# Zero-padded queries for the absorbing products, moved class products and merged P.V products in a hybrid decoder layer

## The chip, the cores and the metric

The kernel runs on the 8 cores of one Trainium2 chip. Each core computes 64 of the 512 tokens (its own query rows) and reads all weights itself; there is no communication between the cores. The metric is the device time in microseconds of the slowest core, as the median of several executions.

## What is computed

One layer of a decoder (DEPTH 1, 512 tokens, width 1024, everything fp32). One input projection feeds three groups of heads side by side: sparse attention with compressed keys, selected blocks and a window (6 heads), dilated attention (6 heads in three groups with steps 1, 4 and 16), and a gated linear recurrence (4 heads). Their outputs are joined in one output projection; then come a squared-ReLU MLP and a gated embedding. Cut to the parts that the change touches:

```python
def _dilated(q, k, v, slopes):            # DIL_PAIRS = ((128, 1), (512, 4), (2048, 16)), 2 heads each
    for qg, kg, vg, sg, w, d in groups:
        dist = jnp.arange(w // d + 1) * d
        pos = t[:, None] - dist[None, :]
        s = jnp.einsum('bhqd,bhqjd->bhqj', qi, ki) - sg[None, :, None, None] * dist
        p, lse = _softmax_masked(s, pos >= 0)
        outs.append(jnp.einsum('bhqj,bhqjd->bhqd', p, vi))
    alpha = jax.nn.softmax(jnp.stack(lses), axis=0)       # the three groups weighed against each other

# sparse attention, per block of queries (n_slc = 8 and SLC_TOPN = 8, WIN = 512: every causal key is in)
o_c = einsum(softmax(q . k_cmp - slope * |t - centre|), v_cmp)
o_s = einsum(softmax(q . k_sel - slope * dist), v_sel)
o_w = einsum(softmax(q . k_win - slope * rel), v_win)
o = g0 * o_c + g1 * o_s + g2 * o_w
```

## The kernel before

Each engine has one hand-written list of instructions, and semaphores tie the lists together; nothing is reordered by a scheduler. SyncE loads the weights as panels of 1 MB into a ring of 22 buffers, in one fixed order, each as soon as its buffer is free. TensorE's list has these stages: the forget gates and compression inputs, the recurrence, the compression MLP (`cmp_job`, line 1130), then the part that is changed, from the absorbing products to the end of the attention (about 82 to 137 us), then the output projection (line 1340, `half_columns`), the MLP (line 1444) and the gate (line 1493).

The names in the changed part:

- **Absorbing products** (`absorb(g)`, line 1214, g = 0 and 1 for the dilated groups with steps 4 and 16). Instead of keys, the queries are multiplied with the key weights (panel `P_DK`), one tile of 128 input columns at a time (8 tiles `n`). The two heads of a group are two products that each contract 64 rows; the queries stand by class (token number modulo 4) in `QT[:, 3:5]`. The result lies in banks 0 and 1 (g = 0) or 2 and 3 (g = 1), one bank per head, and `absorbed(g)` copies it into `AQ`, ScalarE one bank (line 539) and VectorE the other (line 835), each into columns with gaps.
- **Class products** (`class_scores(n)`, n = 0 to 7, line 1224): `AQ` times the input `XS`, class by class; all eight accumulate into bank 7. `whole_x(n)` (VectorE, line 809) makes `XS` for it in four buffers, so `whole_x(n)` for n of 4 and more waits until `class_scores(n - 4)` is done.
- **Scores** of the sparse attention (`scores(u)`, lines 1178 and 1179, two units u at a time), their minimum on VectorE (`score`), their exponential on ScalarE (`prob`), the weighing by sum and gate on VectorE (`weigh`), the transpose on TensorE (`turn`, line 1194) and its copy to `PT` (`turned`, raises `t_ev`).
- **Split products** (`three`, lines 973 to 975): an fp32 product as three products of a rounded part and a rest. `rows_job(P_D0, ...)` makes the keys and values of the group with step 1 (two halves), `value_tiles` all other values. ScalarE (`hi`, line 416) and VectorE (`lo`, line 660) split each such panel beforehand.
- **Compressed attention**: line 1237 (turning the MLP's rows), lines 1248 and 1252 (second layer, semaphore `c2_mm`), line 1265 (compressed scores, `cs_mm`), then a chain of five small VectorE operations (lines 878 to 882) and an exponential (line 576).
- **Scaling** (`scaled`, line 665): `DK0` and `DVT`, keys and values of the group with step 1. TensorE transposes `DVT` at lines 1291 and 1292, and ScalarE's copies of that (lines 579 and 580, `val_ev`) release bank 1 for value tile 3.
- **P.V** (`add_values(u)`, line 1204): for each of six units (three groups g, two kinds b: selected and window) 4 x 2 products of 64 columns into bank 7; the compressed part (line 1363) comes before the last unit. Line 1371 is the dilated P.V in bank 1, and lines 601 and 603 copy both to `MIX`.
- `QD` holds the queries of the dilated group with step 1 by class, head 0 and head 1 in separate columns and the other half of the rows zero; line 1301 is its product.

## Time and profile before

| | us |
|---|---|
| median of 3 runs (lowest, highest) | 225.16 (225.13, 225.58) |
| the profiled execution | 222.94 |
| its span on the slowest core (all cores 219.4 to 221.2) | 221.2 |
| TensorE busy in it | 216.2 (98%) |
| VectorE, ScalarE, GpSimd busy | 94.4, 80.1, 2.9 |
| read from HBM | 64.94 MB |

The profile is that of core 7, the slowest. Its span runs from the first to the last instruction; the rest of the profiled time lies around it. Times in the rows are microseconds from the start of the span. A busy TensorE is not one at its peak, since matmuls are pipelined. "PE" is TensorE's matmul, "DVE" VectorE, "ACT" ScalarE.

### The profile page before, as it was taken

What the parts mean: (1) busy time and instruction counts of PE and PEld (TensorE: products, weight loads), DVE (VectorE), ACT (ScalarE), POOL (GpSimd) and SP (SyncE); (2) the same over time, 40 slices, a digit from 0 to 9 for tenths busy, and PEclk for the clock granted to TensorE, in tenths of its full rate; (3) what the DMA queues carried; (4) which work ended last, traced back from release to release, by engine and by line L of the source; (5) the groups of instructions that cost most, each with busy time, mean ns of one, the idle gap of its engine ahead of it and who ended that gap; (6) DMA issues with size and microseconds to landing.
All of it is one profiled execution on the core that took longest, in us unless ns stands there. A gap on an engine that the chain in (4) does not pass through costs nothing.

```text
span 221.2 us, 3989 instructions; the slowest of 8 cores (219.4 to 221.2 us)
## 1 busy us (share of the span) xinstructions
PE 216.2 (98%) x1715; PEld 143.1 (65%) x1715; DVE 94.4 (43%) x193; ACT 80.1 (36%) x135; POOL 2.9 (1%) x15
## 2 busy tenths in 40 slices
PE   8999999999999999999999999999999999999994
PEld 8888777996987768976686867353333333333594
DVE  1699248999499955674754030040010010000233
ACT  4589098966150374531234242310011011000142
POOL 2000000000020000000000000000000000000000
PEclk9988898999899999999999999999889889999999
DMA  6999999999997099999999999999999999998001
GB/s 131 308 330 313 335 341 342 338 334 354 327 347 231 30 280 287 345 335 345 373 338 311 326 347 339 345 342 356 348 345 338 338 344 341 356 326 311 9 3 47
DMA packets 11393, 65.45 MB, mean 296 GB/s; under 512 B 1648, under 2 KB 2800, under 8 KB 3952
## 3 DMA queue, kind: packets, MB, share of 16 engines
q1 hardware_dynamic: 11232, 65.20, 87.7%
q8 instruction: 13, 0.21, 0.6%
q14 instruction: 4, 0.03, 0.1%
q10 hardware_dynamic: 144, 0.00, 0.0%
HBM read 64.94 MB, written 0.26 MB: 295 GB/s over the span
## 4 chain that ended last, share of the span: by engine, by line
PE 96%; DVE 2%; issue 0%; ACT 0%; POOL 0%; POOLq 0%
PE bank L1340 17%; PE bank L1444 14%; PE bank L973 10%; PE bank L975 9%; PE bank L974 9%; PE bank L1041 5%; PE bank L1005 5%; PE bank L1493 3%; PE bank L1130 3%; PE bank L1024 3%; PE bank L1390 2%; PE bank L1214 2%; PE bank L1178 1%; PE bank L1204 1%; PE bank L1194 1%; PE bank L1224 1%
## 5 line engine op out<-in xcount | busy, mean ns | idle before, releaser
L973 PE MATMUL bank<-WX 128*128 128x512 f32 (+2 forms) x112 | 41.4, 370 | 0.0
L975 PE MATMUL bank<-WX 128*128 128x512 f32 (+2 forms) x112 | 39.0, 348 | 0.0
L974 PE MATMUL bank<-WX 128*128 128x512 f32 (+2 forms) x112 | 39.0, 348 | 0.0
L1340 PE MATMUL bank<-arena 128*64 128x512 f32 x136 | 31.1, 606 | 0.0
L973 PEld LDWEIGHTS bank<-WX 128*128 128x128 f32 x112 | 21.7, 193 | 4.1 <-issue 1.9
L975 PEld LDWEIGHTS bank<-WX 128*128 128x128 f32 x112 | 21.6, 193 | 2.7
L974 PEld LDWEIGHTS bank<-WX 128*128 128x128 f32 x112 | 21.7, 194 | 2.3 <-issue 0.3
L1340 PEld LDWEIGHTS bank<-arena 128*64 128x64 f32 x136 | 9.5, 139 | 17.5 <-issue 17.3
L929 DVE TENSOR_TENSOR arena<-bank,arena 128x256 f32<-128x256 f32 x2 | 0.8, 424 | 40.9 <-ACT arena L611 40.9
L1444 PE MATMUL bank<-late,arena 128*64 128x512 f32 x64 | 16.6, 666 | 0.0
L1444 PE MATMUL bank<-arena 128*64 128x512 f32 x64 | 15.4, 629 | 0.0
L1041 PE MATMUL bank<-WX 128*128 128x512 f32 x48 | 12.1, 414 | 0.0
L1444 PEld LDWEIGHTS bank<-late,arena 128*64 128x64 f32 x64 | 5.0, 151 | 10.2 <-issue 10.1
L950 DVE TENSOR_SCALAR arena<-bank,arena 128x512 f32<-128x512 f32 x2 | 1.5, 751 | 23.6 <-PE bank L1444 23.6
L660 DVE TENSOR_TENSOR WX<-arena,WX 128x2048 fp32r<-128x2048 f32 x5 | 11.4, 2284 | 0.0
L1041 PEld LDWEIGHTS bank<-WX 128*128 128x128 f32 x48 | 9.7, 203 | 1.9
L611 ACT ACTIVATE arena<-bank 128x512 f32<-128x512 f32 x2 | 1.2, 598 | 26.4 <-PE bank L1340 26.4
L1005 PE MATMUL bank<-arena 128*64 128x256 f32 (+1 forms) x96 | 10.5, 377 | 0.0
L416 ACT ACTIVATE WX<-arena 128x2048 fp32r<-128x2048 f32 x5 | 9.6, 1912 | 1.6 <-DMA arena<-wst 1.6
L1444 PEld LDWEIGHTS bank<-arena 128*64 128x64 f32 x64 | 4.5, 142 | 8.0 <-issue 7.9
L1005 PEld LDWEIGHTS bank<-arena 128*64 128x64 f32 x96 | 6.7, 147 | 3.7 <-issue 0.4
L809 DVE TENSOR_TENSOR arena<-WX 128x512 f32<-128x512 f32 x8 | 8.3, 1080 | 0.0
(232 smaller groups left out, 290.8 us busy)
## 6 DMA issues: line engine op xcount, KB each, us to landing
arena<-wst SPq DMA_DIRECT2D x42, 1024.0 KB, 16.9
late<-wst SPq DMA_DIRECT2D x14, 1024.0 KB, 12.7
arena<-twos_in SPq DMA_DIRECT2D x2, 1024.0 KB, 12.4
arena<-ones_in SPq DMA_DIRECT2D x3, 512.0 KB, 7.1
arena<-ctab SPq DMA_DIRECT2D x1, 528.0 KB, 16.1
arena<-first SPq DMA_DIRECT2D x2, 256.0 KB, 3.2
arena<-gpost SPq DMA_DIRECT2D x2, 256.0 KB, 8.0
arena<-xo SPq DMA_DIRECT2D x1, 256.0 KB, 11.0
```

What stands on the lines that cost most here:

```text
L416: nc.scalar.activation(whole(0, n), raw(n), ACT.Copy).then_inc(S["hi_done"], 1)
L660: V2.tensor_tensor(whole(1, n), raw(n), whole(0, n).bitcast(fp32), ALU.subtract).then_inc(S["lo_done"], 1)
L809: V2.tensor_tensor(XS[n % XBUF].rearrange("p (r j) -> p r j", r=4), Xhi[:, n, :].bitcast(fp32).rearrange("p (j r) -> p r j", r=4), Xlo[:, ...
L973: mm(dst, a[0], b[0], start=start, stop=False)
L974: mm(dst, a[0], b[1], start=False, stop=False)
L975: return mm(dst, a[1], b[0], start=False, stop=stop)
L1005: ins = mm(dst[r, 0:w], X2[:, k, :], ring[slot_of[n]][:, k * w:(k + 1) * w], start=(k < 2), stop=(k >= KT - 2))
L1024: mm(bank[5][:, 0:P], ones, ones, start=True, stop=True)
L1041: ins = mm(bank[6 * n + j][:, :], both(w, c, c + P), x[:, k, :], start=first, stop=False)
L1130: ins = mm(bank[2 + b][o:o + 2 * NC, 0:HID], CT[b][:, m, :, :].rearrange("p k n -> p (k n)"), ring[slot_of[n + m // 8]][:, (m % 8) * HID:( ...
L1340: ins = mm(dst[half * OWN:(half + 1) * OWN, :], x, cols_of(n, o, o + 512), start=start, stop=stop)
L1444: ins = mm(bank[up_banks[h][b]][half * OWN:(half + 1) * OWN, :], XL[:, k, :], cols_of(n, c, c + 512), start=(i == 0), stop=(i == KT - 1))
```

## The change

The queries of all three dilated groups are now laid out in `QD` (three slices, each with the zero padding, made by six ScalarE copies instead of three), and each absorbing product contracts all 128 rows with 128 moving columns: 8 products per group instead of 16. Their results fill the two banks of a group one after the other, so `absorbed` copies whole banks without gaps. Both groups are multiplied one after the other, and the copies of both follow each other. `class_scores` 0 and 1 move ahead of the first half of `P_D0`, and 2 and 3 ahead of its second half; the `whole_x` calls move with them on VectorE. The six `add_values` become one block of 16 products with 192 columns (three groups at a time), with the compressed part at its end.

```diff
-        HQ, HGT, QD = QT[:, 5:7, :], QT[:, 7:9, :], QT[:, 9:11, :].rearrange("p n t -> p (n t)")
+        HQ, HGT = QT[:, 3:5, :], QT[:, 5:7, :]
+        QD = view(aB + 5440, NG * P).rearrange("p (n c) -> p n c", c=P)
...
             act.wait_ge(S["z_done"], 3)
-            nc.scalar.activation(QT[:, 3:5, :].rearrange("p n (r i) -> p n r i", r=4),
-                                 bank[2][:, 256:384].rearrange("p (n i r) -> p n r i", n=2, r=4), ACT.Copy)
-            for hh in range(2):
-                r = slice(hh * HD, (hh + 1) * HD)
-                ins = nc.scalar.activation(QD[r, :].rearrange("p (r h i) -> p h r i", r=4, h=2)[:, hh],
-                                           bank[2][r, 192:256].rearrange("p (i r) -> p r i", r=4), ACT.Copy)
+            for n in range(NG):
+                for hh in range(2):
+                    r = slice(hh * HD, (hh + 1) * HD)
+                    ins = nc.scalar.activation(QD[r, n, :].rearrange("p (r h i) -> p h r i", r=4, h=2)[:, hh],
+                                               bank[2][r, 192 + n * OWN:192 + (n + 1) * OWN].rearrange("p (i r) -> p r i", r=4), ACT.Copy)
...
-                nc.scalar.activation(AQ[:, g].rearrange("p k (r h i) -> p h (k r) i", r=4, h=2)[:, 0],
-                                     bank[2 * g][:, :].rearrange("p (x i) -> p x i", i=16), ACT.Copy).then_inc(S["a_act"], 1)
+                nc.scalar.activation(AQ[:, g, 0:4, :].rearrange("p k c -> p (k c)"), bank[2 * g][:, :], ACT.Copy).then_inc(S["a_act"], 1)
 
             absorbed(0)
+            absorbed(1)
             act.wait_ge(S["ch_mm"], 1)
             nc.scalar.activation(CHS.rearrange("p b j n -> p (b j n)"), bank[6][:, 0:8 * NC], ACT.Sigmoid).then_inc(S["ch_sig"], 1)
-            absorbed(1)
...
             absorbed(0)
+            absorbed(1)
             dve.wait_ge(S["ch_sig"], 1)
...
             score(0)
             score(1)
-            absorbed(1)
+            whole_x(4)
+            whole_x(5)
             weigh(0)
             weigh(1)
...
-            act.wait_ge(S["pv_done"], 6)
+            act.wait_ge(S["pv_done"], 1)
...
             def absorb(g):
 
                 for n in range(KT):
-                    for hh in range(2):
-                        r = slice(hh * HD, (hh + 1) * HD)
-                        ins = mm(bank[2 * g + hh][:, n * OWN:(n + 1) * OWN], cols_of(P_DK, g * DM + n * P, g * DM + (n + 1) * P)[r, :],
-                                 QT[r, 3 + g, :], start=(n == 0), stop=(n == KT - 1), skip_group_check=True)
+                    ins = mm(bank[2 * g + n // 4][:, n % 4 * P:(n % 4 + 1) * P], cols_of(P_DK, g * DM + n * P, g * DM + (n + 1) * P),
+                             QD[:, 1 + g, :], start=True, stop=True)
...
             absorb(0).then_inc(S["a_mm"], 1)
+            pe.wait_ge(S["cmp_ev"], 2)
+            absorb(1).then_inc(S["w_used"], 1)
...
             scores(0)
-            absorb(1).then_inc(S["w_used"], 1)
+            pe.wait_ge(S["a_act"], 2)
+            pe.wait_ge(S["a_dve"], 2)
+            class_scores(0)
+            class_scores(1)
...
-            pe.wait_ge(S["a_act"], 2)
-            pe.wait_ge(S["a_dve"], 2)
-            class_scores(0)
-            class_scores(1)
+            class_scores(2)
+            class_scores(3)
             rows_job(P_D0, P, bank[1][:, 0:NEAR], NEAR0).then_inc(S["w_used"], 1)
...
             ins.then_inc(S["cs_mm"], 1)
-            class_scores(2)
-            class_scores(3)
...
-            for u in range(5):
-                add_values(u)
+            pe.wait_ge(S["t_ev"], 6)
+            for b in range(2):
+                for j in range(TT):
+                    for k in range(NKV):
+                        r, c = slice(k * HD, (k + 1) * HD), slice(b * P + k * HD, b * P + (k + 1) * HD)
+                        mm(bank[7][r, 0:NG * OWN].rearrange("p (g t) -> p g t", g=NG), V[:, j, c],
+                           PT[:, b:b + 5:2, j, k * OWN:(k + 1) * OWN], start=(b == 0 and j == 0), stop=False, skip_group_check=True)
...
-            add_values(5)
+            ins.then_inc(S["pv_done"], 1)
```

On TensorE, the absorbing products before (L1214 is `absorb`, L1237 turns the MLP's rows, L1178 and L1179 are scores, L973 the first row of `P_D0`; in brackets the semaphores that a row waits for):

```order
L1214 MATMUL bank<-arena 128x64 [waits row_ev,qd_done,raw_in3]
L1214 MATMUL bank<-arena 128x64 x15
L1237 MATMUL bank<-arena 128x62 [waits row_ev,cmp_ev]
L1237 MATMUL bank<-arena 128x62 x3
L1178 MATMUL bank<-arena 64x512 [waits hgo_ev,rs_hg,row_ev,qt_done]
L1179 MATMUL bank<-arena 64x512
L1178 MATMUL bank<-arena 64x512
L1179 MATMUL bank<-arena 64x512
L1214 MATMUL bank<-arena 128x64 x16
L973 MATMUL bank<-WX 128x192 [waits a_act,lo_done]
```

The same place of the changed kernel, whose lines are numbered anew (L1196 is `absorb`, L1221 turns the MLP's rows, L1174 and L1175 are scores, L1206 is `class_scores`):

```order
L1196 MATMUL bank<-arena 128x128 [waits row_ev,qd_done,raw_in3]
L1196 MATMUL bank<-arena 128x128 x7
L1196 MATMUL bank<-arena 128x128 [waits cmp_ev]
L1196 MATMUL bank<-arena 128x128 x7
L1221 MATMUL bank<-arena 128x62 [waits row_ev,cmp_ev]
L1221 MATMUL bank<-arena 128x62 x3
L1174 MATMUL bank<-arena 64x512 [waits hgo_ev,rs_hg,row_ev,qt_done]
L1175 MATMUL bank<-arena 64x512
L1174 MATMUL bank<-arena 64x512
L1175 MATMUL bank<-arena 64x512
L1206 MATMUL bank<-arena 32x128 [waits whole_set,a_dve,a_act]
L1206 MATMUL bank<-arena 32x128 x7
```

The second group moved ahead of line 1237's products and scores, and the first class products, with the wait for both copies, moved up behind scores.

On VectorE, around the compressed attention before (L872 and L873 raise `c2_ev`, L809 is `whole_x`, here 4 and 5, then 6 and 7; L878 to L882 are the chain on the compressed scores; L665 scales `DK0` and `DVT`; L660 is `lo(P_VB)`):

```order
L862 TENSOR_SCALAR arena<-arena 128x512 [waits dve_seq]
L872 COPY arena<-bank 128x31 [waits z_done,c2_mm]
L873 COPY arena<-bank 31x128
L809 TENSOR_TENSOR arena<-WX 128x512 [waits class_mm] x2
L878 TENSOR_TENSOR arena<-bank,arena 128x96 [waits cs_mm]
L879 TENSOR_REDUCE arena<-arena 128x3 [waits dve_seq]
L880 TENSOR_SCALAR arena<-arena 128x3 [waits dve_seq]
L881 TENSOR_TENSOR arena<-arena 128x96 [waits dve_seq]
L882 TENSOR_TENSOR arena<-arena 128x96 [waits dve_seq]
L809 TENSOR_TENSOR arena<-WX 128x512 [waits class_mm] x2
L665 TENSOR_TENSOR arena<-bank,arena 128x192 [waits half_done]
L665 TENSOR_TENSOR arena<-bank,arena 128x192 [waits w_used]
```

The same place of the changed kernel (L808 is `whole_x` 6 and 7, L664 the scaling):

```order
L861 TENSOR_SCALAR arena<-arena 128x512 [waits dve_seq]
L872 COPY arena<-bank 128x31 [waits z_done,c2_mm]
L873 COPY arena<-bank 31x128
L808 TENSOR_TENSOR arena<-WX 128x512 [waits class_mm] x2
L878 TENSOR_TENSOR arena<-bank,arena 128x96 [waits cs_mm]
L879 TENSOR_REDUCE arena<-arena 128x3 [waits dve_seq]
L880 TENSOR_SCALAR arena<-arena 128x3 [waits dve_seq]
L881 TENSOR_TENSOR arena<-arena 128x96 [waits dve_seq]
L882 TENSOR_TENSOR arena<-arena 128x96 [waits dve_seq]
L664 TENSOR_TENSOR arena<-bank,arena 128x192 [waits half_done]
L664 TENSOR_TENSOR arena<-bank,arena 128x192 [waits w_used]
```

`whole_x` 6 and 7 moved from between the chain and the scaling to ahead of the chain; 4 and 5 moved further up, behind the first two scores.

## Rows read from the trace of the kernel before

**Rows 1.** The page: its first line, and DMA busy tenths in 40 slices.

```profile
span 221.2 us, 3989 instructions; the slowest of 8 cores (219.4 to 221.2 us)
...
DMA  6999999999997099999999999999999999998001
```

**Rows 2.** All waits of TensorE: who waited for whom, us in total, times, longest.

```profile
PE bank L1024 <- POOL arena L378: 1.0, 1, 1.0
PE bank L1291 <- DVE arena L665: 0.9, 1, 0.9
```

**Rows 3.** Windows: stretch, length, busy us per engine, granted clock, DMA share, GB/s.

```profile
82.00:97.00 15.00, 15.00 (x223) 13.30 (x221) 7.75 (x20) 6.05 (x10) 0.00 (x0) 1.00 0.99 322
...
137.00:221.20 84.20, 81.09 (x536) 34.54 (x532) 9.56 (x30) 12.00 (x27) 0.00 (x0) 0.95 0.81 277
```

**Rows 4.** Timeline, TensorE, absorbing products: start, length, line, shape, rows, [idle before].

```profile
82.01 2.00 PE L1214 MATMUL bank<-arena 64*128 64x64 f32 x32
83.94 1.10 PE L1237 MATMUL bank<-arena 128*128 128x62 f32 x8
...
86.00 2.00 PE L1214 MATMUL bank<-arena 64*128 64x64 f32 x32
```

**Rows 5.** Timeline, TensorE, line 1407: all six rows, last five, last three.

```profile
207.66 0.94 PE L1407 MATMUL bank<-arena 128*128 128x128 f32 x6
...
207.88 0.72 PE L1407 MATMUL bank<-arena 128*128 128x128 f32 x5
...
208.10 0.50 PE L1407 MATMUL bank<-arena 128*128 128x128 f32 x3
```

**Rows 6.** Timeline, TensorE, 95 to 101 us, around the transpose of DVT.

```profile
95.43 0.54 PE L1265 MATMUL bank<-arena 64*64 64x32 f32 x12
...
96.91 0.50 PE L973 MATMUL bank<-WX 128*128 128x512 f32 x1
...
98.50 0.64 PE L1224 MATMUL bank<-arena 128*32 128x128 f32 x16
100.01 0.33 PE L1291 MATMUL bank<-arena 128*128 128x128 f32 x1 [0.86 <-DVE arena L665]
...
100.37 0.65 PE L1224 MATMUL bank<-arena 128*32 128x128 f32 x16
100.95 0.50 PE L973 MATMUL bank<-WX 128*128 128x512 f32 x1
```

**Rows 7.** Timeline, VectorE, 88 to 100 us.

```profile
88.04 0.69 DVE L835 COPY arena<-bank 128x512 f32<-128x512 f32 x1
90.81 0.16 DVE L858 RECIPROCAL arena<-arena 128x1 f32<-128x1 f32 x1 [2.07 <-ACT arena L557]
...
96.02 0.26 DVE L878 TENSOR_TENSOR arena<-bank,arena 128x96 f32<-128x96 f32 x1 [1.50 <-PE bank L1265]
...
97.27 2.15 DVE L809 TENSOR_TENSOR arena<-WX 128x512 f32<-128x512 f32 x2
99.33 0.62 DVE L665 TENSOR_TENSOR arena<-bank,arena 128x192 f32<-128x192 f32 x2
```

**Rows 8.** Timeline, ScalarE: after the query copies, and at DVT's copies.

```profile
60.72 0.39 ACT L519 ACTIVATE arena<-bank 128x256 f32<-128x256 f32 x1 [1.12 <-PE bank L1120]
...
97.58 1.90 ACT L416 ACTIVATE WX<-arena 128x2048 fp32r<-128x2048 f32 x1
100.48 0.28 ACT L579 ACTIVATE arena<-bank 128x128 f32<-128x128 f32 x1 [1.00 <-PE bank L1292]
```

**Rows 9.** Timeline, TensorE: compression MLP (256 columns), and the P.V block.

```profile
74.39 3.67 PE L1130 MATMUL bank<-arena 128*62 128x256 f32 x32
...
131.98 2.50 PE L1204 MATMUL bank<-arena 128*64 128x64 f32 x80
134.41 0.56 PE L1363 MATMUL bank<-arena 32*64 32x64 f32 x12
...
135.42 1.63 PE L1371 MATMUL bank<-arena 128*64 128x64 f32 x40
```

More of the change, by code:

```diff
@@ L873, in _ @@
             V2.tensor_copy(vcR[0:NC], bank[6][0:NC, 320:448].rearrange("p (k e) -> p k e", k=NKV)).then_inc(S["c2_ev"], 1)
-            whole_x(4)
-            whole_x(5)
+            whole_x(6)
+            whole_x(7)
             dve.wait_ge(S["cs_mm"], 1)
@@ L1162, in _ @@
             cmp_job(1, P_C1)
-            units = [(g, b) for g in range(NG) for b in range(2)]
             def scores(u):
@@ L1300, in _ @@
             class_scores(7)
-            mm(bank[7][:, 288:288 + NEAR], QD, DK0, start=True, stop=True).then_inc(S["s_mm"], 1)
+            mm(bank[7][:, 288:288 + NEAR], QD[:, 0, :], DK0, start=True, stop=True).then_inc(S["s_mm"], 1)
             value_tiles(1, (0, 1, 2, 3)).then_inc(S["vk_mm"], 1)
```

27 lines of the change are left out of this document (7 added, 20 removed).

## The prediction, written before the result was known

> **What bounds the kernel now.** I first read the page's span and its DMA slices [rows 1], then the list of what TensorE waited for [rows 2], then busy time by stage [rows 3]. TensorE is busy 15.00 of 15.00 us between 82 and 97 us, at a granted clock of 1.00. In the whole execution it waits for another engine twice: 1.0 us at the very start, and 0.9 us at line 1291, for VectorE's line 665. No transfer is among its waits, and the DMA slices are full for 37 of 40 slices of 5.5 us and nearly empty afterwards, so the last weights are in place some 15 us ahead of the end. So this program is as long as TensorE's list of instructions plus that one wait; an engine beside it counts only where TensorE comes to stand behind it. After the changed stages (82 to 137 us) nothing but TensorE's own work follows, so what is saved there should arrive at the end in full.
>
> One reading aid. The trace has two MATMUL rows for each plain fp32 product (32 for 16), and one for a transpose or for each of the three split products. Where the array's tile shape changes between two blocks, the next block starts only some 0.07 us before the last product of the block before has ended, so every such change of shape costs a pipeline's tail.
>
> **The absorbing products.** Before, each of two groups is 16 products of 64 rows (32 rows of the trace): from 82.01 to 83.94, 1.93 us, and 2.00 us from start to end the second time [rows 4], of which 0.07 is overlap, so 1.93 again. Between them lie the eight rows of line 1237 (1.10 us less the overlap: 1.03, to 84.97) and scores. Together 1.93 + 1.03 + 1.93 = 4.89 us. After, each group is 8 products of 128 rows with 128 moving columns, hence 16 rows of the trace, and the two groups and line 1237 follow each other with the same 128x128 shape. That very product stands in the trace at line 1407: six rows take 0.94, the last five 0.72, the last three 0.50 [rows 5]. So one more costs (0.72 - 0.50) / 2 = 0.11 us, and the first interval is 0.22. The eight of line 1237 (128x128 with 62 columns) come to about the same: (1.10 - 0.28) / 7 = 0.117, where 0.28 is what is left of 0.50 after two steps of 0.11. After: 40 x 0.111 = 4.44, plus 0.10 for the slow first step and 0.10 for the tail into scores, 4.64. **Gain 0.25 us**; bounds from 0.117 each throughout (4.88, nothing gained) to 0.35.
>
> That the contraction is no longer packed in two halves costs nothing by these rows: a pair of 64-row products took 1.93 / 16 = 0.12 us, one full-width product of twice the columns 0.11. The Trainium skill speaks against such a step: TensorEngine Tiling (Array Packing), section Theoretical Speedup, gives up to 2x for a small dimension of at most 64 when the array is tiled, so unpacking could double the time of the group; the sum by it is rival 2. The trace does not bear that out for this shape, and the Trainium skill's TensorE: Matmul & The Clock Gate, section LDWEIGHTS, offers a reason: a weight load's time goes by its columns (P / 1.2 ns, 107 ns for 128) and not by its rows.
>
> **Moved class products.** The 8 calls of class_scores keep their rows. Calls 0 and 1 go ahead of the first half of P_D0, and calls 2 and 3 take their former place behind c2. Each block is still entered and left with a change of shape, so I cost the move itself at nothing. The wait for a_act and a_dve (the copies of the absorbed queries out of PSUM) now stands ahead of calls 0 and 1, and behind it are queued all of P_D0 and everything later on TensorE. The second group's copies start about 0.05 us after its products and take 0.69 on VectorE [rows 7] and no longer on ScalarE, while TensorE has 8 x 0.111 of line 1237 and 1.03 of scores (84.97 to 86.00) to do, 1.9 us: about 1.1 us of cover. If it were gone, the copy's 0.7 us would stand bare.
>
> **The wait at line 1291.** This is the large term. Before, VectorE ran the sums for whole_x 6 and 7 (97.27, 2.15 us for both) after the compressed-score chain and ahead of the scaling of DK0 and DVT (99.33, 0.62 us) [rows 7]; TensorE's transpose of DVT starts at 100.01 where the block before it (98.50, class_scores 4) would have let it go after 0.58, as the same block does from 100.37 to 100.95 [rows 6]. 100.01 - 98.50 - 0.58 = 0.93 us lost. After, whole_x 6 and 7 stand ahead of that chain. The new race starts where the products of line 1265 end (95.43 + 0.54 = 95.97, in the old times). VectorE: starts 0.05 later, 1.25 for the chain (96.02 to 97.27), 0.62 for the two scalings, 0.06 to reach TensorE: DVT is there 1.98 us after that end. TensorE: line 1265's block lasts 0.47 to the next start, so it is 0.07 ahead of the end; then value tiles as from 96.91 to 98.50, 1.59, and class_scores 4, 0.58: it arrives 2.10 us after. So the wait goes, with only 0.12 us to spare. VectorE must be free by then: it has the 2.15 us of whole_x 6 and 7 more to do ahead of the chain, and before it stood idle for 2.07 us ahead of the first weighing and for 1.50 us right ahead of the chain [rows 7], 3.6 us in all. **Gain 0.93 us**, bounds 0.6 (the race lost by 0.3) to 0.93.
>
> What is late next is the release of bank 1, for which value tile 3 waits. ScalarE makes its 1.90 us split of P_VB after the compressed scores' exponential and only then copies DVT's transposes (100.48) [rows 8]. From the same event: the split starts after 97.58 - 95.97 = 1.61, takes 1.90, and two copies of 0.28 at most follow: 4.1 us. TensorE comes there after 2.10, the transposes (100.01 to 100.37: 0.36), class products (0.58), three split products (half of 1.59) and class products again: 4.4. Cover 0.3 us. Later waits are covered by more.
>
> **P.V.** Before: 80 + 12 + 16 rows, from 131.98 to 135.42, 3.44 us [rows 9]. One of the 64-column kind takes 2.50 / 80 = 0.031 with its share of the tail. After: 32 rows with 192 columns, then the 12. Nearest rows: line 1130 with 256 columns in the same paired form, 3.67 / 32 = 0.115 with its tail, which is 0.086 for 192 columns; three times the 64-column one would be 0.094. I take the nearer in form and width, line 1130: 32 x 0.086 = 2.75, less 0.07 overlap, plus 0.49 for the twelve (0.56 less 0.07): 3.17. **Gain 0.2 us** (0.27 rounded down, since the tail does not shrink with the columns); bounds 0 (with 0.094) to 0.35. The new wait for the sixth t_ev costs nothing: ScalarE raises it ahead of the values for which TensorE waited anyway.
>
> **Edits at nothing.** Three more small ScalarE copies for the padded queries, 0.2 us each, lie ahead of a 1.12 us idle stretch [rows 8]. The wider memset runs on an idle GpSimd. Panel P_DK's buffer is free earlier, and the transfers, queued deep, do not mind.
>
> **Sum.** 0.25 + 0.93 + 0.2 = 1.4 us. The profiled execution took 222.94 us (span 221.2), so it would become 221.5 (span 219.8). The timed runs have a median of 225.16, 2.2 us above the profiled one; the stretch between 137 and 221 us has a mean granted clock of 0.95 [rows 3], and such stretches may be longer there. The changed stages ran at 1.00, and I take the same 1.4 us off the median: 223.8 us.
>
> **Rivals.**
> 1. The wait is not removed but changes its place: VectorE falls behind the value tiles (the margin is 0.12 us), or bank 1 comes late (0.3 us). Then half of the 0.93 or more is given back, and the gain is about 0.5: 224.7. For it: both margins are thin. Against: both paths start from the same event.
> 2. Unpacking doubles the group. If each full-width row costs the 0.22 us of the first interval instead of 0.11, 32 of them take 7.0 instead of 3.5, and the kernel is 3.5 - 1.4 = 2.1 us slower: 227.3. It turns slower from 0.155 per row on. That is what the rule from the Trainium skill's TensorEngine Tiling page would make of it. Against: five rows in sequence at 0.11 at line 1407. For: there both operands are the same tile of ones.
> 3. Transfers set the end, and 1.4 us earlier work just waits for weights: 225.2, no change. Against: no wait for a transfer in the trace and 15 us without transfers at the end.
> 4. The granted clock falls in the changed stages or stays low for longer behind them. Were the mean over the 84.2 us behind them 0.92 instead of 0.95 [rows 3], they would take 84.2 x 0.03 / 0.92 = 2.7 us more: 226.5. Nothing in the trace says that it should.
>
> **How the numbers follow.** A measurement of this kernel can tell about 0.2% (0.45 us) from no change. Forecast (gain 0.8 to 2.0) 0.72; rival 1 0.13, of which 0.08 still counts as faster; rival 2 0.06; rival 3 0.05; rival 4 0.04. Faster 0.72 + 0.08 = 0.80; same 0.05 + 0.05 = 0.10; slower 0.06 + 0.04 = 0.10. Range: the sum's bounds (0.6 + 0 + 0 to 0.93 + 0.35 + 0.35) give 223.5 to 224.6; with rival 1 and half a microsecond of drift between executions I state 222.9 to 224.9.
>
> **What would show it.** In the trace after: 40 rows of 128x128 from the first absorbing product to scores in 4.6 us; no idle TensorE ahead of DVT's transpose and none ahead of value tile 3; the P.V block 0.2 us shorter; everything behind it earlier by 1.4 us. Wrong would be rows of 0.2 us in the absorbing products, a wait for line 664 of the changed kernel (the scaling), or a wait for the copies of the absorbed queries.

## The result, and the profile after

The changed kernel takes **221.82 us** (median of 19 runs). The kernel before, timed in the same rounds, takes 223.29 us (19 runs), so the change is worth 1.47 us by the medians; the ratio is 0.9928 with a 95% interval of 0.9906 to 0.9950, and 223.29 x (1 - 0.9928) = 1.6 us [1.1 to 2.1]. The medians are over all runs, while ratios and their intervals, here and below, leave out the runs in which the cores of one die ran over 1% longer than those of the other at a lower clock. The prediction said 1.4 us off, but off a median of 225.16: it named 223.8 us with a range of 222.9 to 224.9, and 221.82 lies below that range. What was removed was sized well; the level from which it was removed was not.

The profiled executions alone would hide the gain: 222.94 us before, 223.18 us after. The view of the cores, first of the kernel after, tells why (columns: core, span, mean granted TensorE clock).

```profile
core 0: 219.2 us, clock 0.961
...
core 2: 221.4 us, clock 0.949
core 3: 221.2 us, clock 0.949
...
core 7: 218.9 us, clock 0.960
```

Of the kernel before, the same view:

```profile
core 0: 220.7 us, clock 0.961
...
core 2: 220.7 us, clock 0.961
...
core 7: 221.2 us, clock 0.959
```

Core 2 sets the time after, and it had a stretch at a low clock that core 2 before had not. Its busy time by stage shows where: from 80 to 96 us the granted clock is 0.82, which falls on the changed part.

```profile
80.00:96.00 16.00, 16.00 (x175) 14.30 (x174) 9.01 (x18) 6.04 (x10) 0.00 (x0) 0.82 1.00 324
```

So cores with the same clock have to be compared: core 0 went from 220.7 to 219.2 us, core 7 from 221.2 to 218.9. The rows that follow are of core 7, the core that the rows of before show too; its changed stages ran at a granted clock of 1.00 in both kernels.

All waits of TensorE in the kernel after, where [rows 2] had two:

```profile
PE bank L1022 <- POOL arena L379: 1.0, 1, 1.0
```

The wait for VectorE's scaling is gone, and no other has taken its place. The timeline of TensorE after (start, length, line, shape, rows):

```profile
81.01 3.84 PE L1196 MATMUL bank<-arena 128*128 128x128 f32 x32
84.68 1.00 PE L1221 MATMUL bank<-arena 128*128 128x62 f32 x8
85.61 0.64 PE L1174 MATMUL bank<-arena 64*64 64x512 f32 x1
...
86.64 1.08 PE L1206 MATMUL bank<-arena 128*32 128x128 f32 x32
87.64 0.36 PE L971 MATMUL bank<-WX 128*128 128x192 f32 x1
...
95.15 0.54 PE L1249 MATMUL bank<-arena 64*64 64x32 f32 x12
...
96.65 0.40 PE L972 MATMUL bank<-WX 128*128 128x512 f32 x1
96.88 0.40 PE L973 MATMUL bank<-WX 128*128 128x512 f32 x1
97.21 0.65 PE L1206 MATMUL bank<-arena 128*32 128x128 f32 x16
97.79 0.33 PE L1273 MATMUL bank<-arena 128*128 128x128 f32 x1
...
98.73 0.50 PE L971 MATMUL bank<-WX 128*128 128x512 f32 x1
99.07 0.40 PE L972 MATMUL bank<-WX 128*128 128x512 f32 x1
...
100.20 0.50 PE L971 MATMUL bank<-WX 128*128 128x512 f32 x1
...
129.79 2.77 PE L1345 MATMUL bank<-arena 128*64 128x192 f32 x32
132.49 0.56 PE L1350 MATMUL bank<-arena 32*64 32x64 f32 x12
132.98 1.68 PE L1358 MATMUL bank<-arena 128*64 128x64 f32 x40
```

Three differences answer to the three terms of the sum. Both absorbing groups and the MLP's rows take 81.01 to 85.61 = 4.60 us, where [rows 4] add up to 4.89: 0.29 us less. The transpose of DVT at 97.79 (line 1291 before, L1273 now) follows its class products after 0.58 with no idle time. P.V takes 129.79 to 132.98 = 3.19 us, where [rows 9] have 3.44: 0.25 less. From the first absorbing product to the dilated P.V it is 51.97 us (132.98 - 81.01) against 53.41 before (135.42 - 82.01, [rows 4, 9]): **1.44 us**, and 0.29 + 0.93 + 0.25 = 1.47. Core 7 as a whole gained 2.3 us, more than that: its first absorbing product also starts 1.0 us earlier (81.01 against 82.01), which no part of the change accounts for, and from the dilated P.V to the end of the span it takes 85.9 us after and 85.8 before. So what the change brings is read from this stretch and not from a core's span.

### The profile page after: what moved, and what is told of

Read it like the earlier page. It is cut to its first block, busy times and chain, and to the rows that moved or that the text cites. A ratio compares the mean times of both kernels' runs of the same rounds, so it can differ in the third digit from the quotient of the medians.

```text
span 221.4 us, 3799 instructions; the slowest of 8 cores (217.7 to 221.4 us)
## 1 busy us (share of the span) xinstructions
PE 217.3 (98%) x1619; PEld 142.8 (64%) x1619; DVE 94.4 (43%) x193; ACT 80.4 (36%) x138; POOL 3.2 (1%) x15
## 4 chain that ended last, share of the span: by engine, by line
PE 98%; DVE 0%; ACT 0%; issue 0%; POOL 0%; POOLq 0%
PE bank L1322 18%; PE bank L1431 14%; PE bank L971 10%; PE bank L973 9%; PE bank L972 9%; PE bank L1039 5%; PE bank L1003 4%; PE bank L1480 3%; PE bank L1128 3%; PE bank L1022 3%; PE bank L1206 2%; PE bank L1196 2%; PE bank L1377 2%; PE bank L1174 1%; PE bank L1190 1%; PE bank L1345 1%
## 5 line engine op out<-in xcount | busy, mean ns | idle before, releaser
L973 PE MATMUL bank<-WX 128*128 128x512 f32 (+2 forms) x112 | 39.3, 351 | 0.0
L1322 PE MATMUL bank<-arena 128*64 128x512 f32 x136 | 32.6, 631 | 0.0
L973 PEld LDWEIGHTS bank<-WX 128*128 128x128 f32 x112 | 21.9, 196 | 2.7
L1431 PE MATMUL bank<-arena 128*64 128x512 f32 x64 | 15.3, 625 | 0.0
L1039 PE MATMUL bank<-WX 128*128 128x512 f32 x48 | 11.2, 391 | 0.0
L1003 PE MATMUL bank<-arena 128*64 128x256 f32 (+1 forms) x96 | 9.7, 358 | 0.0
L808 DVE TENSOR_TENSOR arena<-WX 128x512 f32<-128x512 f32 x8 | 8.2, 1074 | 0.2 <-PE bank L1206 0.2
```

Of the source, the lines that this page charges most:

```text
L808: V2.tensor_tensor(XS[n % XBUF].rearrange("p (r j) -> p r j", r=4), Xhi[:, n, :].bitcast(fp32).rearrange("p (j r) -> p r j", r=4), Xlo[:, ...
L973: return mm(dst, a[1], b[0], start=False, stop=stop)
L1003: ins = mm(dst[r, 0:w], X2[:, k, :], ring[slot_of[n]][:, k * w:(k + 1) * w], start=(k < 2), stop=(k >= KT - 2))
L1039: ins = mm(bank[6 * n + j][:, :], both(w, c, c + P), x[:, k, :], start=first, stop=False)
L1322: ins = mm(dst[half * OWN:(half + 1) * OWN, :], x, cols_of(n, o, o + 512), start=start, stop=stop)
L1431: ins = mm(bank[up_banks[h][b]][half * OWN:(half + 1) * OWN, :], XL[:, k, :], cols_of(n, c, c + 512), start=(i == 0), stop=(i == KT - 1))
```

## The experiments

Three kernels each make one part of the change (e1, e4, e3; the three together are the changed kernel), the others undo, combine or extend parts of it. They ran on other chips than the result. The chip of e7 to e10 granted a clock of 1.00 almost throughout, and the kernel before takes some 216 us there. On the chip of e0 to e3 and e11 it takes as long when all cores have that clock, but in many executions two or more cores ran at a mean clock of 0.87 and it took some 240 us; on the chip of e4 to e6 most cores ran at 0.87 every time. So e4 to e6 and e11 are read from the cores at full clock. "The stretch" below is that from the first absorbing product to the dilated P.V, 53.42 us before and 51.97 after on every core at full clock.

### e0: the kernel before, unchanged

> The kernel before, unchanged, once more. The prediction took its level from three executions with a median of 225.16 us; the later median of 19 is 223.29. Theory: executions differ by one more stretch of lower granted clock (in the changed kernel's profiled execution it lasted 15 us on cores 2 and 3), so times fall in two groups, near 222.8 with a mean clock of 0.96 on the slowest core and near 225 with about 0.95, and the three were of the second group. Rival: the level drifts evenly between sessions, and times lie anywhere between 222.6 and 225.6 without the clock telling them apart. The ratio to the kernel before should be 1.000 either way.

The ratio to itself is 0.9991 [0.9959, 1.0023], and the runs with all cores near a clock of 1.00 take 215.7 to 216.6 us. Neither group of the theory, nor the drift of its rival, occurs on this chip, so this run can't decide between them. But it is the same program that had 225.16 us in three runs and 223.29 in nineteen: the level belongs to the chip and its clock, and a difference or a ratio carries over where a median does not.

### e2: the scalings alone moved

On VectorE, against the kernel before:

```diff
-            whole_x(6)
-            whole_x(7)
             scaled((S["half_done"], 4), DK0, bank[0][:, 0:NEAR], R[:, NEAR0:SEQ])
             scaled((S["w_used"], P_D0 + 1), DVT, bank[1][:, 0:NEAR], R[:, NEAR0:SEQ])
+            whole_x(6)
+            whole_x(7)
```

> The kernel before with one edit: on VectorE the two scalings that make DK0 and DVT stand ahead of whole_x 6 and 7 instead of behind them. Theory: the 0.93 us wait of TensorE at the transpose of DVT is VectorE's order alone; DVT is ready some 2.1 us earlier, TensorE passes without waiting, and everything behind it comes 0.93 us earlier: ratio 0.996, about 222.4 against 223.3. Rival (the wait moves): TensorE then waits for whole_x 6 ahead of the seventh class product, or for the copies that release bank 1, and half or more of the 0.93 is given back: ratio 0.998 or above.

Ratio 0.9967 [0.9955, 0.9979], 0.7 us of 216; the wait is gone and the stretch is 52.51 us, 0.91 shorter. The wait at line 1291 was VectorE's order and nothing else: no product had to move on TensorE to be rid of it.

### e4: the order alone, absorbing products still packed

On TensorE, against the kernel before (ScalarE and VectorE follow as in the change):

```diff
             absorb(0).then_inc(S["a_mm"], 1)
+            pe.wait_ge(S["cmp_ev"], 2)
+            absorb(1).then_inc(S["w_used"], 1)
...
             scores(0)
-            absorb(1).then_inc(S["w_used"], 1)
+            pe.wait_ge(S["a_act"], 2)
+            pe.wait_ge(S["a_dve"], 2)
+            class_scores(0)
+            class_scores(1)
```

> The kernel before with the order of the change alone: both absorbing groups together, class products 0 and 1 behind scores, 2 and 3 ahead of the second half of P_D0, whole_x 6 and 7 ahead of the compressed-score chain. The absorbing products stay packed (64 rows each), P.V stays in six blocks. Theory: the wait at the transpose of DVT goes (0.93 us) and one or two changes of tile shape with it (0.2 us): 1.1 us, ratio 0.995. If the packed form is the better one once the groups stand together, the stretch from the first absorbing product to scores is shorter here than the 4.6 us of the changed kernel: 64 rows at 0.056 and 8 at 0.112 with two tails, 4.8 us, so I expect it 0.2 us longer. Rival (the order helps only through the full-width shape): the wait stays above 0.5 us.

On cores 4 and 5 no wait, and the stretch is 52.37 us, 1.05 shorter; absorbing products to scores 4.75 us. (Class products 2 and 3 move here too, which the excerpt leaves out.) So the order brings the 0.93 of the wait and 0.12 more: with both packed groups side by side a change of tile shape is gone. The absorbing products' 0.29 us can't be shared out between the order and the padded form: the order alone brings 0.14 of it (4.75 against 4.89), the padded form alone, in e1 below, the whole 0.29. Both save changes of shape between the same blocks, and in the changed kernel the second of the two finds less left to save.

### e3: the merged P.V alone

```diff
-            for u in range(5):
-                add_values(u)
+            pe.wait_ge(S["t_ev"], 6)
+            for b in range(2):
+                for j in range(TT):
+                    for k in range(NKV):
...
-            add_values(5)
+            ins.then_inc(S["pv_done"], 1)
```

> The kernel before with the merged P.V block alone. Theory: the stretch from the first P.V row to the first dilated one shrinks from 3.44 to 3.2 us, since the streamed columns stay the same (96 x 64 and 32 x 192) and only the small cost per instruction falls: 0.24 us, ratio 0.999. Rival (a fixed cost of each instruction that the pairs do not hide): 64 rows fewer at 25 ns or more, 1.6 us, ratio 0.993.

P.V 3.19 us instead of 3.44, the stretch 53.20. The ratio, 0.9983 [0.9942, 1.0024], can't tell 0.25 us from nothing; the rows can.

### e1: the padded absorbing products alone

```diff
-                    for hh in range(2):
-                        r = slice(hh * HD, (hh + 1) * HD)
-                        ins = mm(bank[2 * g + hh][:, n * OWN:(n + 1) * OWN], cols_of(P_DK, g * DM + n * P, g * DM + (n + 1) * P)[r, :],
-                                 QT[r, 3 + g, :], start=(n == 0), stop=(n == KT - 1), skip_group_check=True)
+                    ins = mm(bank[2 * g + n // 4][:, n % 4 * P:(n % 4 + 1) * P], cols_of(P_DK, g * DM + n * P, g * DM + (n + 1) * P),
+                             QD[:, 1 + g, :], start=True, stop=True)
```

The queries in `QD` and the copies of `absorbed` are as in the change.

> The kernel before with the padded full-width absorbing products alone; all orders stay, and the six P.V blocks too. Theory: a full-width row costs 0.115 us with real operands, so each group takes 15 x 0.115 + 0.30 = 2.0 us against 1.93 before, and since the groups stay apart, no change of shape between them and the MLP's turn is saved on the second one; nothing is gained or lost on the path, within 0.2 us (ratio 0.999 to 1.001). Rival (unpacking doubles the group): 2 x 16 rows at 0.22 us, 3.5 us longer, ratio 1.015. The wait of 0.9 us at the transpose of DVT stays in both.

**All expectations fell.** The ratio is 1.0237 [1.0219, 1.0255]: some 5 us slower. The view of the cores:

```profile
core 0: 219.1 us, clock 0.983
core 1: 212.7 us, clock 0.999
...
core 3: 218.4 us, clock 0.992
...
core 7: 218.3 us, clock 0.990
```

On five cores the stretch is 53.13 us, 0.29 shorter, where the expectation had nothing gained. Cores 0, 3 and 7 span 5 to 6 us more than these, and not at the absorbing products. The timeline of TensorE on core 0, some 50 us behind them:

```profile
128.38 2.50 PE L1202 MATMUL bank<-arena 128*64 128x64 f32 x80
130.81 0.56 PE L1359 MATMUL bank<-arena 32*64 32x64 f32 x12
131.30 0.45 PE L1202 MATMUL bank<-arena 128*64 128x64 f32 x7
134.30 0.80 PE L1202 MATMUL bank<-arena 128*64 128x64 f32 x9 [2.55 <-issue]
```

In the middle of a block of like products, after 80 + 12 + 7 rows of P.V, TensorE stands idle for 2.55 us (3.39 and 3.37 on the other two cores), and the releaser is "issue": it waited for nothing that the profile shows. What the trace does show is in the DMA view: packets of the instruction queue, 16 KB each. Of core 0, between 131 and 133 us:

```profile
q8 instruction: 1, 0.02, 2.8%
```

By the packet records this packet starts at 132.0 to 132.1 us on the three cores with the stall, and at 125.5 to 127.7 us on the five without. In the kernel before (e0) it starts at 119.0 to 120.5 on all eight. That made a theory for the next runs: TensorE ran out of instructions.

### e7 and e8: who exposes the late packet

e7 is the changed kernel with P.V as before; e8 is the kernel before with padded absorbing products and merged P.V.

The edit of e7, against the changed kernel:

```diff
-            pe.wait_ge(S["t_ev"], 6)
-            for b in range(2):
-                for j in range(TT):
-                    for k in range(NKV):
...
+            for u in range(5):
+                add_values(u)
```

> The change without its third part: padded absorbing products and the new order, with P.V left as 80 + 12 + 16 small products. By the sum of the parts alone (order -1.05, padded form -0.14) it is 1.2 us faster than the kernel before: ratio 0.9945, no idle TensorE between 128 and 137 us. By the supply theory (in the padded kernel alone, the three cores that stood idle for 2.55 to 3.39 us inside the P.V block are the ones whose 16 KB packet of the instruction queue started at 132 us instead of 125.5 to 127.7, and that block uses up its many short products before the packet is there) this kernel has the same late packet and the same P.V rows, so on at least one core it stands idle for 2 to 3.5 us inside the P.V block and loses some 1.5 us more to a halved granted clock behind it: ratio 1.010 to 1.020, slower than before.

> Padded absorbing products and merged P.V, with the order as before. If the stall of the padded kernel comes from the supply of instructions to the long row of short P.V products, the merged block (44 rows instead of 108) lives through a late packet: no idle time in P.V on any core, -0.29 - 0.25 = 0.5 us faster than before, ratio 0.9975, although some cores may again show the packet at 132 us or later. If the padded products themselves bring the stall, whatever P.V looks like, it stays at a ratio of 1.02 with idle time of 2.5 to 3.4 us near 132 us.

e7: ratio **1.0191** [1.0150, 1.0233], 220.5 us against 215.9. The changed kernel without its smallest part is slower than the kernel before. Cores 4 and 5 stall in the profiled execution. TensorE on core 4:

```profile
127.08 2.50 PE L1202 MATMUL bank<-arena 128*64 128x64 f32 x80
...
130.00 0.45 PE L1202 MATMUL bank<-arena 128*64 128x64 f32 x7
132.98 0.70 PE L1202 MATMUL bank<-arena 128*64 128x64 f32 x9 [2.53 <-issue]
```

The same place to the row, 80 + 12 + 7. e8: ratio 0.9988 [0.9959, 1.0017] and no stall on any core; the stretch is 52.9 us, 0.5 shorter, as both parts by their rows. Its packet comes late all the same: on seven of eight cores 3.5 to 4.6 us after P.V has begun. TensorE on core 0 of e8, where it starts at 131.8 us:

```profile
127.48 2.77 PE L1345 MATMUL bank<-arena 128*64 128x192 f32 x32
130.19 0.56 PE L1350 MATMUL bank<-arena 32*64 32x64 f32 x12
130.68 1.68 PE L1358 MATMUL bank<-arena 128*64 128x64 f32 x40
132.19 4.03 PE L1322 MATMUL bank<-arena 128*64 128x512 f32 x18
```

No gap: 44 rows use up the list more slowly than 108. The stall goes with the unmerged P.V and not with the padded products alone. That it never occurs with the merged P.V is not shown: in one of e8's ten runs a single core is 3 to 4 us longer than the rest (216.6 us at a clock of 0.992), as a stalled core is, but the kernel before has such a run as well (217.1 us at 0.991), and no trace of either was kept.

e7 also prices what follows a stall. Core 4 spans 217.9 us, core 5 214.6, the six others 211.9 to 212.6, though both idled 2.53 us. Busy time by stage on core 4 (the third number from the end is the granted clock):

```profile
130.00:133.00 3.00, 0.47 (x13) 0.33 (x10) 0.00 (x0) 0.00 (x0) 0.00 (x0) 0.87 1.01 341
133.00:136.00 3.00, 3.00 (x50) 2.77 (x51) 0.00 (x0) 0.33 (x1) 0.00 (x0) 0.50 0.98 341
136.00:139.00 3.00, 3.00 (x12) 0.94 (x12) 0.00 (x0) 1.82 (x3) 0.00 (x0) 0.50 1.04 347
```

and on core 5:

```profile
130.00:133.00 3.00, 0.52 (x15) 0.45 (x14) 0.00 (x0) 0.02 (x1) 0.00 (x0) 1.00 0.95 325
133.00:136.00 3.00, 3.00 (x48) 1.79 (x48) 0.00 (x0) 1.85 (x3) 0.00 (x0) 1.00 1.02 358
```

On core 4 the granted clock fell to 0.50 (1.2 GHz) after the idle time, on core 5 it stayed at 1.00. From the dilated P.V to the end core 4 takes 84.42 us, core 5 81.84 as a core without a stall, and P.V with its gap took core 4 another 0.2 us longer. By the stretch, core 5 takes 54.97 us where the cores without a stall take 52.22 (one of them 52.57, see e11). So the stall itself costs 2.75 us, of which 2.53 is idle time, and the clock behind it some 2.8 more where it falls.

### e11: the same number of instructions taken away elsewhere

The padding takes 32 rows and as many weight loads out of TensorE's list. So this kernel leaves the products packed and P.V unmerged and takes just as many away elsewhere.

In class_scores of the kernel before:

```diff
-                for g in range(2):
+                for g in range(1 if n in (0, 1, 5, 6) else 2):
```

> The kernel before, with packed absorbing products and unmerged P.V, but with the second group's class products of calls 0, 1, 5 and 6 left out: 16 products, 32 rows of the trace and as many weight loads, just as many as the padding takes out of TensorE's list. So part of the class scores is missing from the output. A half call is 8 rows of about 0.031, so by the rows alone it is 4 x 0.25 = 1.0 us faster, ratio 0.9953, with no idle TensorE in P.V. If the stall in P.V hangs on how many instructions stand ahead of it in TensorE's list (and not on the padded products themselves), the 16 KB packet that starts near 120 us before now starts between 124 and 132 us, and on at least one core TensorE stands idle for 2 to 3.5 us inside P.V: ratio 1.010 to 1.020, slower although it does less.

In four of the six executions, and in all of the kernel before beside them, two or more cores ran at a clock of 0.87, so no ratio is given; the profiled one took 219.08 us with all cores near 1.00. The stall is back, without any padded product. TensorE on core 2, the slowest (217.3 us):

```profile
127.41 2.50 PE L1204 MATMUL bank<-arena 128*64 128x64 f32 x80
...
130.33 0.45 PE L1204 MATMUL bank<-arena 128*64 128x64 f32 x7
133.57 0.50 PE L1204 MATMUL bank<-arena 128*64 128x64 f32 x9 [2.80 <-issue]
```

Again after 80 + 12 + 7 rows. Core 0 stalls too (2.25 us); the six others do not and span 212.2 to 214.0. In e1, e7 and e11 together 7 of 24 cores stall: those whose packet starts 3.2 to 4.3 us after P.V's first row. On the 17 others it starts 1.2 us after it or earlier. Every stall begins 3.37 us after P.V's first row, and ends 2.3 to 2.5 us after the packet's start. That the length of the list decides is shown by this run, which has no padded product.

The packet records do not name an engine, but counting TensorE's MATMUL rows does tie this packet to TensorE's list. In e0 it starts when TensorE has done 988 to 995 rows, on all eight cores. In e1, e7 and e11 it starts after 992 to 1001 rows on 13 of the 17 cores without a stall and after 1011 to 1043 on the other four, and all seven stalls lie at one place, between rows 1100 and 1101. P.V's first row is the 1034th in the kernel before and the 1002nd with 32 rows fewer ahead of it; so the same place of the list lay some 8 us ahead of P.V in time and now lies at its edge. On core 7 of e7, whose packet starts 1.2 us after P.V's first row, row 1101 comes 0.35 us late: a stall only just missed. From P.V's first row TensorE needs 3.15 us to the start of row 1101 in e1 and e7, but 7.7 us with the merged P.V, and there the latest packet seen (4.6 us) is still in time. That the packet holds row 1101 and what follows fits all these cores and is not read from its contents. Why it starts up to a hundred rows later on some cores than on others stays open.

### e6: whole_x 6 and 7 put back behind the chain

On VectorE, against the changed kernel:

```diff
-            whole_x(6)
-            whole_x(7)
             dve.wait_ge(S["cs_mm"], 1)
...
+            whole_x(6)
+            whole_x(7)
             scaled((S["half_done"], 4), DK0, bank[0][:, 0:NEAR], R[:, NEAR0:SEQ])
```

> The changed kernel with one edit undone: whole_x 6 and 7 stand again between the compressed-score chain and the scaling. Theory: the wait at the transpose of DVT comes back, VectorE needing 2.1 us more after the chain against 0.13 us of cover, so TensorE waits about 1.9 us here (more than before, since it arrives earlier behind the chain without class products 2 and 3 in between): the kernel is 2 us slower than the changed one and 0.4 us slower than the kernel before, ratio 1.002. Rival (the class products' move removed the wait): no wait, ratio 0.993.

The wait is back. TensorE on core 5, at the transpose of DVT:

```profile
96.48 0.47 PE L1273 MATMUL bank<-arena 128*128 128x128 f32 x1 [1.85 <-DVE arena L664]
```

1.85 us is twice the wait of before, since the change took two calls of class products (1.0 us) out of TensorE's way to it. But the stretch is 55.36 us, 1.94 over that of before, not 0.4. Busy time by stage on core 5 shows the rest:

```profile
95.00:97.00 2.00, 0.52 (x2) 0.23 (x2) 2.00 (x4) 0.96 (x1) 0.00 (x0) 0.87 1.03 332
97.00:99.00 2.00, 2.00 (x19) 1.40 (x19) 1.62 (x1) 0.43 (x2) 0.00 (x0) 0.50 0.95 328
```

The idle time is followed by a granted clock of 0.50, and the stretch from DVT's transpose to the product with DK0 takes 5.8 us instead of 4.3. The 0.86 us of idle time in the kernel before [rows 6] had no such price. Nor does the 1.85 us have it every time: in the runs (without one of 253 us) ten of sixteen readings of cores 4 and 5 show a clock of 0.992 and spans of 214.9 to 216.5 us, the other six 1.00 and 213.4 to 214.6, against 213.0 to 214.3 for the kernel before on these cores. So the order on VectorE is a needed half of the change: without it the kernel is some tenths slower than before, as expected, and about 2 us slower where the clock falls.

### e5 and e9: fewer, longer class blocks; e10: the changed kernel again

e5 and e9 are one program, run on two chips; on TensorE, against the changed kernel:

```diff
             class_scores(3)
+            class_scores(4)
+            class_scores(5)
             rows_job(P_D0, P, bank[1][:, 0:NEAR], NEAR0).then_inc(S["w_used"], 1)
...
             value_tiles(0, (0, 1))
-            class_scores(4)
+            class_scores(6)
+            class_scores(7)
...
-            class_scores(5)
+            mm(bank[7][:, 288:288 + NEAR], QD[:, 0, :], DK0, start=True, stop=True).then_inc(S["s_mm"], 1)
             value_tiles(0, (2,))
-            class_scores(6)
```

> The changed kernel with its six blocks of class products made into three: 0 and 1 as they are, 2 to 5 behind c2, 6 and 7 behind the first value tiles; DVT's transposes, DK0's product and the first turn follow that block. Theory: each block alone costs about 0.15 us of tail and another 0.12 to 0.2 us of tail in the products ahead of it, since the tile's shape changes twice; three blocks fewer save 0.8 us, and the waits stay covered (whole_x 6 and 7 end 0.6 us ahead of the compressed scores): ratio 0.989 against the kernel before. Rival (shape changes are free, and only busy time counts): nothing beyond the changed kernel, ratio 0.993. A wait of value tile 3 for bank 1 of up to 0.3 us would show as idle TensorE there.

> The changed kernel with class products 2 to 5 in one block behind c2 and 6 and 7 in one block behind the first two value tiles, timed again. On four undisturbed cores it was 2.48 us ahead of the kernel before between the absorbing products and the dilated P.V. Ratio to the kernel before 0.988 to 0.990, and 1.0 us below the changed kernel in the same rounds; no idle TensorE but at the start.

> The changed kernel itself, beside the kernel before on the same chip. The sum of its parts by the trace is -1.45 us: ratio 0.9933 to 0.9935 whatever the level of this chip (some 216 us at a full granted clock, some 223 with two or three stretches at 0.81). If a late instruction packet also stalled the changed kernel, single cores would show idle time near 130 us and the ratio would come nearer to 1.

e5 showed a stretch of 50.94 us on four cores at full clock, 1.03 less than the changed kernel, and e9's trace has the same 50.94. e9, on the chip with all cores at 1.00: **0.9878** [0.9846, 0.9910], 213.43 us against 215.91; the changed kernel in the same rounds: 0.9951 [0.9925, 0.9977], 214.76 us. So the change's gain is found again on another chip (its interval holds the 0.9933 of the rows), and the merged class blocks beat both kernels. e10's profiled execution shows no stall, though on four of its eight cores the late packet starts about 3.5 us after P.V's first row: the merged P.V keeps the changed kernel from what stopped e7. Why e9 gains: in the timeline of the kernel after, class block 4 takes 0.58 us from start to next start (97.21 to 97.79), half of the double block takes 0.50 (86.64 to 87.64), the row ahead of the block 0.33 instead of 0.23 (96.88 to 97.21, against 96.65 to 96.88), and the first row behind the next one 0.34 (98.73 to 99.07). So by these rows each separate block costs an estimated 0.08 + 0.10 + 0.11 = 0.29 us of changes of shape, and e9 has three of them fewer: 0.87 of the 1.03 us. The remaining 0.16 is not accounted for.

## Why the prediction was wrong, and where it was right

**The level: wrong, and it alone put the time outside the range.** The step reads "I take the same 1.4 us off the median: 223.8 us", with "half a microsecond of drift between executions" in the range. The three runs behind 225.16 were the upper of two groups: of the 19 runs of the kernel before, twelve lie between 222.6 and 223.6, six between 224.0 and 225.6, and one at 236.3. The changed kernel has the same two groups, and there the clocks of the cores are recorded: its runs up to 222.2 us have none of cores 0 to 3 below 0.960, those from 223.1 to 224.4 have two or four of these at 0.947 to 0.949, 2 us longer, as core 2 above. (For the kernel before only the times of its runs are on record, so that its upper group had the same low clock is inferred from this one. The lower groups, twelve runs each, have medians of 223.0 and 221.6: 1.4 us apart.) The profiled run before, 222.94 us, was of the lower group, and the prediction saw it 2.2 us under the median and guessed that "such stretches may be longer there". It then held to the upper group and gave it no width. Off 222.94 the same sum gives 221.5, off 223.29 it gives 221.9; 221.82 was measured. The range had to span both groups. Of the change itself the forecast held: the whole interval of the ratio lies more than 0.2% below 1, the case that had a chance of 0.80.

**Absorbing products: right.** Predicted gain 0.25 (4.64 us), measured 0.29 (4.60). A full-width row cost 3.67 / 32 = 0.115 us rather than 0.111; the eight rows behind them took 0.93 with their tail, where 0.99 was counted. It is the gain of the padded form and of the new order together, which overlap: e1 has 0.29 from the padded form alone, e4 0.14 from the order alone.

**Rival 2, the doubled rows: refuted.** 0.115 us a row, not 0.22. The Trainium skill's TensorEngine Tiling (Array Packing), section Theoretical Speedup, promises up to 2x for packing a dimension of at most 64; here two packed 64-row products took 0.12 us and one padded product with twice the columns 0.115, so the measurement decides against it for this shape. The weight loads took 188 ns for 64 rows (line 1214 before) and 192 ns for 128 rows (line 1196 after), both with 128 columns: the rows hardly count, as the prediction quoted, but its 107 ns is not what these took.

**Class products and their new wait: right.** No wait appears. VectorE's copy of the second group, below, ends at 85.57, and the class products start at 86.64: 1.07 us of cover, 1.1 predicted.

**The wait at line 1291: right, with its margin.** Gain 0.93 predicted, 0.93 found, and e2 gets 0.91 from VectorE alone. VectorE in the kernel after:

```profile
84.88 0.69 DVE L834 COPY arena<-bank 128x512 f32<-128x512 f32 x1 [1.09 <-PE bank L1196]
...
92.49 2.05 DVE L808 TENSOR_TENSOR arena<-WX 128x512 f32<-128x512 f32 x2
95.74 0.26 DVE L878 TENSOR_TENSOR arena<-bank,arena 128x96 f32<-128x96 f32 x1 [1.21 <-PE bank L1249]
...
96.99 0.61 DVE L664 TENSOR_TENSOR arena<-bank,arena 128x192 f32<-128x192 f32 x2
```

whole_x 6 and 7 fit ahead of the chain with 1.21 us to spare. From the end of the compressed scores (95.15 + 0.54 = 95.69) the scaled DVT is there after 96.99 + 0.61 + 0.06 - 95.69 = 1.97 us (1.98 predicted), and TensorE comes after 97.79 - 95.69 = 2.10 (2.10 predicted). The race was won by 0.13 us. e6 shows what losing it by 1.85 us costs: the whole gain, and about 2 us more where the clock falls. Rival 1 was priced without the clock; the 0.86 us wait of the kernel before had no such price, and what a loss by a few tenths would cost is in no run.

**Bank 1: right, with more cover.** ScalarE after:

```profile
97.30 1.90 ACT L417 ACTIVATE WX<-arena 128x2048 fp32r<-128x2048 f32 x1
...
99.25 0.26 ACT L579 ACTIVATE arena<-bank 64x128 f32<-64x128 f32 x1
```

The bank is free at 99.51, and value tile 3 starts at 100.20: 0.6 us of cover (allowing 0.06 for the way) where 0.3 was predicted.

**P.V: the term right, its worth not seen.** 0.2 predicted, 0.25 measured, alone and in the change. That the change kept its gain as a whole is partly luck: this smallest term hid a loss that the prediction did not look for. By e7 (220.51 us) and e10 (214.76) it is worth 5.7 us once the absorbing products are padded, because it keeps a late instruction packet from being felt. The prediction priced TensorE's list as if every instruction were there when its turn came. No rival named the supply of instructions, and neither did the bounds: the padded form had "nothing gained" as its worst end, rival 2 looked for its loss in the rows themselves, and alone it lost 5 us some 50 us behind them.

**Rivals 3 and 4: not what moved the time.** Rival 4's first half did occur in the profiled execution, as a clock of 0.82 from 80 to 96 us on cores 2 and 3, with 2 us of span; six of the 19 runs have such cores. But the kernel before has six of 19 in its upper group too, so no run shows that the change brings it. Behind the changed stages core 7 had a clock of 0.95 from 135 to 219 us, the 0.95 of [rows 3]. Rival 3 did not occur: the DMA slices of the page after still end empty, as in [rows 1]:

```profile
span 221.4 us, 3799 instructions; the slowest of 8 cores (217.7 to 221.4 us)
...
DMA  6999999999996699999999999999999999996001
```

(The prediction counted 37 full slices before; its row has 33 nines, and one empty slice near 75 us. Nothing in the sum rests on that count.) On core 7, what was saved at 97 and 130 us arrived at the end to 0.1 us.

## What to carry to other kernels

Take a predicted difference off a level only when the runs behind that level are known to be of the same clock as the profiled one; otherwise let the range span both levels. On an engine whose in-order list is the bound, a margin of a tenth of a microsecond can be read from the trace by starting both paths at one event, but the price of losing it can include a clock that falls behind the idle time. And the parts of a change are not additive: try each alone and each left out, because one part may hide a cost that another brings, here, as far as the traces show, short products that use up the instruction list faster than it is refilled.

## What the runs showed of the hardware

- **Instructions are a transfer too.** The trace shows 16 KB packets of an instruction queue beside the weights. With 64 instructions fewer ahead of it, one of them started 5 to 12 us later (119.0 to 120.5 us in e0, 125.5 to 132.1 in e1), and where it started over 3 us into a block of 64-column products (0.031 us each) TensorE stood still for 2.25 to 3.39 us with "issue" as the only releaser, always between the same two rows of its list (1100 and 1101).
- **Idle time has a price behind it.** Idle times of 1.85 us (e6) and 2.53 us (e7, core 4) were followed by a granted clock of 0.50 and cost 1.5 and 2.8 us more; 2.53 us on core 5 of e7, 0.86 us in the kernel before, and e6's wait in six of sixteen readings were not.
- **Two cores of one die can differ.** Cores 2 and 3 of the profiled execution after had a mean clock of 0.949, cores 0 and 1 beside them 0.961, and that was 2 us of span.
- **A change of tile shape has a price of its own**, an estimated 0.29 us for a block that stands alone among products of another shape: as much as the padded form of the absorbing products brought (0.29 in e1).
